# Causal mask of the attention's first pass added on VectorE, and its maxima turned into four rows by one matmul

**Profiler page.** How to read it: one execution, slowest core, us unless ns; L and a number is a source line. 1 busy time by engine, 2 the same in 40 slices (tenths; PEclk the granted TensorE clock), 3 DMA queues, 4 the chain that set the end, 5 groups by cost and what they waited for, 6 DMA issues and landing times. The chain is left out here.

```text
span 1093.7 us, 14585 instructions; the slowest of 8 cores (1068.3 to 1093.7 us)
## 1 busy us (share of the span) xinstructions
PE 943.0 (86%) x5542; PEld 715.9 (65%) x5542; DVE 596.2 (55%) x1004; ACT 315.8 (29%) x611; POOL 148.5 (14%) x265
## 2 busy tenths in 40 slices
PE   6098979999999999999988993569999999774897
PEld 4086868879888787878756773236656666432684
DVE  5135835547273655647458652537757774369413
ACT  6114123131141413131242210164344434305101
POOL 2031700000000000000000002012324431006000
PEclk9599978888899999999999996569879987886699
DMA  6333414425144443625432618975656840490111
GB/s 193 80 88 102 105 50 105 91 89 117 50 137 69 116 101 101 125 90 135 148 111 78 123 49 71 225 151 112 140 122 139 174 91 5 134 284 2 39 58 58
DMA packets 127680, 116.42 MB, mean 106 GB/s; under 512 B 82950, under 2 KB 98800, under 8 KB 125426
## 3 DMA queue, kind: packets, MB, share of 16 engines
q1 hardware_dynamic: 122218, 93.43, 35.0%
q0 software_dynamic: 4352, 22.05, 9.7%
q10 hardware_dynamic: 1040, 0.00, 0.1%
HBM read 82.43 MB, written 33.02 MB: 106 GB/s over the span
## 5 line engine op out<-in xcount | busy, mean ns | idle before, releaser
L1178 PE MATMUL banks<-x_hi,w_hi 128*128 128x512 f32 x488 | 200.5, 411 | 16.9 <-DVE u_stage L930 6.6
L1178 PE MATMUL banks<-x_lo,w_hi 128*128 128x512 f32 x488 | 198.0, 406 | 0.0
L1178 PE MATMUL banks<-x_hi,w_lo 128*128 128x512 f32 x488 | 197.9, 405 | 0.0
L1178 PE MATMUL banks<-w_hi,x_hi 128*128 128x390 f32 x256 | 100.7, 393 | 50.2 <-ACT v_stage L1062 24.8
L1178 PEld LDWEIGHTS banks<-x_hi,w_hi 128*128 128x128 f32 x488 | 96.1, 197 | 43.3 <-issue 16.8
L1474 ACT ACTIVATE probs<-banks,negc 128x512 f32<-128x512 f32 (+7 forms) x192 | 86.6, 480 | 124.0 <-PE banks L1525 113.3
L1178 PEld LDWEIGHTS banks<-x_hi,w_lo 128*128 128x128 f32 x488 | 96.0, 197 | 21.9
L1178 PEld LDWEIGHTS banks<-x_lo,w_hi 128*128 128x128 f32 x488 | 96.2, 197 | 20.1
L1391 DVE TENSOR_REDUCE part_max<-banks 128x1 f32<-128x512 f32 x120 | 79.5, 685 | 32.3 <-PE banks L1500 24.1
L1523 PE MATMUL banks<-qhi,k_hi_lo 128*128 128x512 f32 (+7 forms) x192 | 79.4, 414 | 18.9 <-ACT qlo L1459 18.1
L1178 PEld LDWEIGHTS banks<-w_hi,x_hi 128*128 128x128 f32 x256 | 52.8, 206 | 62.3 <-ACT v_stage L1062 25.6
(11 more groups left out here) (381 smaller groups left out, 1475.7 us busy)
## 6 DMA issues: line engine op xcount, KB each, us to landing
x_raw<-in_x_t SPq DMA_DIRECT2D x72, 256.0 KB, 4.6
w_lo_raw<-in_w_in SPq DMA_DIRECT2D x5, 1536.0 KB, 9.2
out_v_all<-v_stage SPq DMA_DIRECT2D x32, 192.0 KB, 3.9
u_ft<-u_stage SPq DMA_DIRECT2D x24, 256.0 KB, 2.0
khi_t<-k_split SPq DMA_DIRECT2D x24, 256.0 KB, 2.3
klo_t<-k_split SPq DMA_DIRECT2D x24, 256.0 KB, 2.6
u_chunks<-u_ft SPq DMA_DIRECT2D x64, 96.0 KB
k_hi_lo<-khi_t POOLq DMA_DIRECT2D x12, 512.0 KB, 7.3
```

Source lines behind the costliest of these rows:

```text
L1178: mm = pe.matmul(dst, lhsT, rhs, start=(k == 0 and ws is whi and xs is xhi), stop=(k == KD - 1 and ws is wlo))
```

**Timings so far.**

| | before |
|---|---|
| median of 3 runs | 1119.46 us (1107.37 to 1126.72) |
| span of the profiled execution, slowest core | 1093.7 us (cores: 1068.3 to 1093.7) |
| TensorE busy / VectorE busy in the span | 943.0 us (86%) / 596.2 us (55%) |
| attention | about 681 to 940 us of the span |
| first pass, TensorE: `banks<-k_one,qone` 128x512 | 120 times, 549 ns mean |
| first pass, TensorE: `banks<-mask_qk,identb` 128x512 | 48 times, 390 / 391 / 650 ns (least, median, most) |
| first pass, VectorE: `part_max<-banks` 128x512 | 120 times, 685 ns mean |
| granted TensorE clock, 675 to 723 / 735 to 747 / 795 to 807 / 807 to 819 us | 0.50 / 1.00 / 0.51 / 1.00 |

**Computes.**

```python
def fox_attend(q, c_q, q_pos, k, v, c_k):
    s = jnp.einsum('bqhd,bkhd->bhqk', q, k).astype(jnp.float32) * (HEAD_DIM ** -0.5)
    s = s + jnp.swapaxes(c_q, 1, 2)[..., :, None] - jnp.swapaxes(c_k, 1, 2)[..., None, :]
    causal = jnp.arange(k.shape[1])[None, :] <= q_pos[:, None]
    s = jnp.where(causal, s, -jnp.inf)
    p = jax.nn.softmax(s, axis=-1)
    return jnp.einsum('bhqk,bkhd->bqhd', p.astype(v.dtype), v)
```

**Patch.** The matmul with the mask is gone from the first pass. VectorE instead adds the mask to the bank and takes the maximum in one instruction (`tensor_tensor_reduce`), writing the sum back to the bank; chunks off the border keep the plain reduction. One matmul turns all four columns of maxima (one for each 128 queries) into four rows of 128. `max_row` multiplies them by a constant pattern (`own_tile`), so that the row r of four holds the maxima of its own 128 queries and zeros elsewhere; the row of ones in the keys' operand becomes four such rows, so the operands of the low product have 69 rows where they had 66. GpSimd builds the pattern once.

```diff
+    KONE = HD + QT + 1
...
-        qone = sb("qone", [HD + 2, NF, OWN], F32R)
+        qone = sb("qone", [KONE, NF, OWN], F32R)
...
-        kone = sb("k_one", [HD + 2, 2, T], F32R)
+        kone = sb("k_one", [KONE, 2, T], F32R)
...
+        own_tile = sb("own_tile", [P, QT, P])
...
-                    sp.dma_start(kone[HD:HD + 1, h].bitcast(F32), c.one_row).then_inc(c_in[h], 16)
-                sp.dma_start(kone[HD + 1:HD + 2, h % 2].bitcast(F32), c.negc_rows[h:h + 1, :]).then_inc(c_in[h % 2], 16)
+                    sp.dma_start(kone[HD:HD + QT, h].bitcast(F32), c.one_row[0].partition_broadcast(QT)).then_inc(c_in[h], 16)
+                sp.dma_start(kone[HD + QT:KONE, h % 2].bitcast(F32), c.negc_rows[h:h + 1, :]).then_inc(c_in[h % 2], 16)
...
+                    own_rows = own_tile[HD:HD + QT]
+                    pool.memset(own_rows, 0.0).then_inc(own_made, 1)
+                    pool.wait_ge(own_made, 1)
+                    pool.affine_select(out=own_rows, in_=own_rows, pattern=[[-1, QT], [0, P]], compare_op=ALU.not_equal,
+                                       fill=1.0, base=0, channel_multiplier=1).then_inc(own_made, 1)
...
-                    dve.tensor_reduce(pm[:, h % 2, r, ch:ch + 1], c.bank[banks[n % len(banks)]][:], AX.X, ALU.max).then_inc(pre_max, 1)
+                    best, bank, diagonal = pm[:, h % 2, r, ch:ch + 1], c.bank[banks[n % len(banks)]], ch - 2 * r
+                    if diagonal >= 0:
+                        dve.tensor_tensor_reduce(bank[:], bank[:], c.mask_qk[:, TB * diagonal:TB * (diagonal + 1)], 1.0, NEG,
+                                                 A_, ALU.max, best).then_inc(pre_max, 1)
+                    else:
+                        dve.tensor_reduce(best, bank[:], AX.X, ALU.max).then_inc(pre_max, 1)
...
-                dve.tensor_copy(qlo[HD:HD + 1, h], c.bank[5][HD:HD + 1, :]).then_inc(m_done, 1)
+                if h == 0:
+                    dve.wait_ge(own_made, 2)
+                rows, shape = slice(HD, HD + QT), [QT, QT, P]
+                dve.tensor_tensor(qlo[rows, h].rearrange("r (a q) -> r a q", q=P), c.bank[5][rows, 0:P].unsqueeze(1).to_broadcast(shape),
+                                  own_tile[rows], M_).then_inc(m_done, 1)
...
-                    diagonal = ch - 2 * r
-                    mm = pe.matmul(bank[:], qone[:, h, r * P:(r + 1) * P], kone[:, h % 2, TB * ch:TB * (ch + 1)], start=True, stop=True)
-                    if diagonal >= 0:
-                        mm = pe.matmul(bank[:], c.identb[:], c.mask_qk[:, TB * diagonal:TB * (diagonal + 1)], start=False, stop=True,
-                                       skip_group_check=True)
-                    mm.then_inc(pre_s, 1)
+                    pe.matmul(bank[:], qone[:, h, r * P:(r + 1) * P], kone[:, h % 2, TB * ch:TB * (ch + 1)], start=True, stop=True
+                              ).then_inc(pre_s, 1)
...
-                for r in range(QT):
-                    mm = pe.matmul(c.bank[5][HD:HD + 1, r * P:(r + 1) * P], nm[:, h % 2, r:r + 1], c.ident[:], start=True, stop=True,
-                                   skip_group_check=True)
-                mm.then_inc(nm_tr, 1)
+                pe.matmul(c.bank[5][HD:HD + QT, 0:P], nm[:, h % 2, :], c.ident[:], start=True, stop=True, skip_group_check=True).then_inc(nm_tr, 1)
...
-                pe.matmul(bank[:, q0:OWN], kone[:, j, keys], qlo[0:HD + 2, h, q0:], start=False, stop=True)
+                pe.matmul(bank[:, q0:OWN], kone[:, j, keys], qlo[0:KONE, h, q0:], start=False, stop=True)
```

More of the change, by code:

```diff
@@ L1264, in fox @@
         pre_s, pre_max, nm_done, nm_tr, m_done = (sem(n) for n in ("pre_s", "pre_max", "nm_done", "nm_tr", "m_done"))
+        own_made = sem("own_made")
         sc, ex, pv, added, added_pool = sem("scores"), sem("exp_done"), sem("pv_done"), sem("added"), sem("added_pool")
@@ L1357, in _ @@
                 if h == 0:
+                    own_rows = own_tile[HD:HD + QT]
[3 more added lines that the diff above has]
+                                       fill=1.0, base=0, channel_multiplier=1).then_inc(own_made, 1)
+                    pool.wait_ge(own_made, 2)
                     pool.memset(acc_pool[:, :, 0:q_from(POOL_TILES[0])], 0.0).then_inc(ones_set, 1)
@@ L1370, in split_q @@
             def split_q():
-                dve.memset(qone[HD:HD + 2, 0].bitcast(F32), 1.0).then_inc(q_ready, 1)
+                dve.memset(qone[HD:KONE, 0].bitcast(F32), 1.0).then_inc(q_ready, 1)
                 dve.wait_ge(q_ready, 1)
-                dve.memset(qone[HD:HD + 1, 0].bitcast(F32), 0.0).then_inc(q_ready, 1)
+                dve.memset(qone[HD:HD + QT, 0].bitcast(F32), 0.0).then_inc(q_ready, 1)
                 dve.wait_ge(q_in[0], 32)
@@ L1377, in split_q @@
                 dve.wait_ge(q_ready, 3)
-                dve.memset(qlo[HD:HD + 2, 0].bitcast(F32), 0.0).then_inc(q_ready, 1)
+                dve.memset(qlo[HD:KONE, 0].bitcast(F32), 0.0).then_inc(q_ready, 1)
                 dve.tensor_copy(qone[0:HD, 0], qhi[0:HD, 0].bitcast(F32)).then_inc(q_ready, 1)
@@ L1455, in _ @@
             act.activation(qone[0:HD, 1:], qhi[0:HD, 1:].bitcast(F32), ACT.Copy).then_inc(q_high, 1)
-            for n, (rows, value) in enumerate(((qone[HD:HD + 2, 1:], 1.0), (qone[HD:HD + 1, 1:], 0.0), (qlo[HD:HD + 2, 1:], 0.0))):
+            for n, (rows, value) in enumerate(((qone[HD:KONE, 1:], 1.0), (qone[HD:HD + QT, 1:], 0.0), (qlo[HD:KONE, 1:], 0.0))):
                 r = rows.shape[0]
```

**Predicted.** The prediction took TensorE to bound the attention, with VectorE limiting each head's last tiles: 8.8 (masks) + 1.3 (masks at half clock) + 3.6 (turning maxima) - 2 (VectorE) = 11.7 us less, giving 1108 us, range 1096 to 1121.

**Effect.** Change in run time: +1.3%.

The changed kernel is slower: 1121.33 us median of 4 runs (1118.89 to 1124.07), beside 1115.63 us for the kernel before on the same chip (median of 4, 1107.37 to 1126.72). The ratio is 1.0131, with a 95% interval of 1.0076 to 1.0186; the two medians alone give 1.005, and the highest run of before lies above all four of the changed kernel. The profiled execution spans 1117.2 us on its slowest core (1099.0 to 1117.2 over the cores) where the one before had 1093.7 us (1068.3 to 1093.7).

A forecast was written before the change was run, and what follows sets the result against it.

The forecast's parts named there:

- TensorE sets the pace in the attention: Attention from head 0's second pass on: TensorE busy all but about half a microsecond of each 12, VectorE with slack.
- The sizes of the savings: TensorE, heads 1 to 5: 40 masks save 8.8 us plus about 1.3 at half clock; turning the maxima saves 3.6 us.
- That allowance: Last key tiles of a head: VectorE becomes the limit there, so 2 us of the saving is taken back.
- Head 0's savings: Head 0's first pass: saves nothing, as TensorE then waits 18.1 us for ScalarE to fill rows of the queries.
- VectorE's fused instruction costs about what the plain one does: Border chunks on VectorE: fused instruction about the plain reduction's 0.69 us, with 0.1 us more allowed.
- The way that was named for a slower kernel: Last tiles before each turn: VectorE at twice the plain reduction overruns TensorE's saving, about 1125 us; no separate chance given.
- the price of the clock: Masks under another head's second pass: 0.22 us each at full clock, twice that at half; half-dozen at half add 1.3 us.

**Why the prediction was wrong.**

It forecast 1108 us (1096 to 1121) from 11.7 us less work, and faster. Measured: 1121.33 us, by the ratio 1.3% slower than before (1.0131, 1.0076 to 1.0186).

The main cause: taking the dense mask matmuls away lets TensorE's clock fall from 2.4 to 1.2 GHz in the narrow last key tiles of every head. In the median of eight cores the attention has 112.2 us at half the clock instead of 56.7, and with falls counted over all eight cores, 46 instead of 18. That this is what costs the time is shown by the changed kernel with eight matmuls a head added that nobody reads, of the masks' own size, in key tiles 20 to 27: it has 32.8 us at half the clock and takes 0.985 of the time of before (0.972 to 0.997). The same eight in key tiles 8 to 15 leave 112.0 us at half the clock, and the kernel takes 1.017 of the time of before (1115.91 and 1129.47 us beside 1104.09). That the masks' leaving brings it on is shown by the falls at the end of a head: with the masks of key tiles 20 and 21 on TensorE (the kernel before, the one with only the turn changed, and the changed one with the masks put back beside the fused instruction) the clock fell there in 50 of 113 passages that had run from tile 20 to tile 26 at the full clock; without them (the changed kernel, the one with only the mask moved, and the changed one with just the last two masks put back) in 84 of 93. VectorE's fused instruction isn't what decides there: with it and the masks together the clock fell in 14 of 33, beside 18 of 40 before.

- TensorE sets the pace in the attention: right. With half of the half-clock time taken off, the attention went from 185.8 to 173.0 us; with 0.42 of it, which is what it cost over the cores of the kernel before, from 190.4 to 182.6.
- The sizes of the savings: right as far as the runs can tell. The forecast gave the masks 10.1 us and the turn of the maxima 3.6 us. With the mask moved alone the work fell by 7.6 us, with the turn alone by 3.4 us, with both by 12.8 us (at 0.42: 5.4, 2.5 and 7.8), against a sum of 11.7 us that took back 2 us for VectorE. That allowance was about right too: four masks in key tiles 20 to 27 saved 0.39 us at the full clock and not 0.88, about 0.5 us a head, as TensorE waited more there.
- Head 0's savings buy nothing: right. Its first pass went from 17.1 to 15.5 us in the median of the cores, and the wait behind it, for ScalarE to fill rows of the queries, from 18.1 to 19.3 us on the profiled cores.
- VectorE's fused instruction costs about what the plain one does: right. It is two instructions, 0.70 and 0.14 us, but overlapped; two border chunks took 0.715 us each where two plain ones took 0.66.
- The way that was named for a slower kernel, VectorE at twice the price, did not happen. The kernel is slower all the same, at 1121.33 us where that way was given 1125, for another reason; that the numbers are close is luck.
- The step that failed is the price of the clock: "a mask costs 0.22 us at the full clock and twice that at half the clock", with "about 1.3 us more for the half-dozen that fall in stretches at half the clock". The half-clock stretches were priced as if they stood still while the work under them changed. They were in the page of before, and they followed the work: 17 of the 18 falls over eight cores came in the same key tile, 27, of a head, and on some cores in some heads only. A kernel that is on the edge in this way shows it by its cores: from 725 to 925 us core 3 ran at a clock of 0.98 and ended after 1068.3 us, the others at 0.84 to 0.93 and after 1075.0 to 1093.7 us, for the same instructions. Each us at half the clock cost the attention 0.42 us. At that rate the 55.5 us that were added cost 23 us against 8 us of work saved, at half a us for each 28 us against 13; either way about the 14.7 us by which the attention grew.

The Trainium skill bears on this in "TensorE: Matmul & The Clock Gate", section "Part 1: The HAM clock gate (the "warmup" mystery)": the throttled state is the default, and activity of TensorE releases it. The trace agrees in part: in the changed kernel the clock goes back to full in key tile 7 of the next head in 40 of 46 cases, but TensorE had been busy all along, in one case for 20.50 of the 20.50 us at half the clock. Its section "HAM oscillation — how this bites in real kernels" puts such a round of falls down to waits for data between bursts. Here the trace shows something else: on the slowest core of the changed kernel TensorE was busy for 19.61 of the 20.5 us before a fall, and for 11.11 of the last 12, with no wait longer than 0.36 us in these 12. Its matmuls were short and narrow. The measurement decides. Whether the narrow matmuls or the short waits between them tip the clock is not shown: the late matmuls changed both (TensorE idle for 0.23 us of 9.02 in key tiles 20 to 27, where it was for 0.89 of 8.76 after the change and 0.66 of 9.15 before). In the kernel before, passages that fell and passages that held were alike in both up to key tile 26.

Two more things stay open. The kernel with only the turn of the maxima changed is 0.7% slower than before (1.002 to 1.012) although its profile shows no longer attention; its clock over the whole span was lower in all eight runs (0.888 to 0.893 for 0.894 to 0.900), which by an estimate is worth 6 of the 7.6 us, but in which stage is not known. And the masks put back on TensorE beside VectorE's fused instruction took away 33.7 of the 55.5 us of half clock, not all, and left the kernel 1.8% above before.

**What to carry to other kernels.**

Before taking matmuls out of a stretch where they are short and narrow, look at the granted clock there on every core. If it falls at the same place on some cores and not on others, the stretch is on the edge, and dense work, even redundant, may be holding it; here two masks or eight unread matmuls just ahead of the fall counted, and two masks in the tile of the fall, or the eight matmuls twelve tiles earlier, did not. Price a change there at both clocks, with the half-clock stretches allowed to grow. When a change that removes work comes out slower, compare the time at half the clock before looking for a new wait; an unread matmul placed ahead of the fall is a quick test.

**What the runs showed of the hardware that was not expected.**

- TensorE's clock halved while the engine was busy for 11.11 of 12 us by the profile, in the key tiles where scores are 192 to 80 columns wide, and in the changed kernel then stayed at half for 13.7 to 34.1 us each time, in 40 of 46 cases up to key tile 7 of the next head, through its widest tiles.
- Work that nobody reads made the kernel 1.5% faster than before (0.3 to 2.8%), and by the two ratios (0.9846 to 1.0131, taken on two chips) about 3% faster than the same kernel without it.
- The place of eight matmuls among 32 key tiles was worth 36.0 us of an attention of about 220 us by the profiles, and 40 us of a core's span over three and two runs (1069.7 and 1109.7 us on average).
- In one kernel and one execution the clock fell in 18 passages through the same tiles and held in 22, with the same 6.65 us and the same 0.51 us of idle time ahead of the place.
